# Attention scores on the four 64 x 64 quarters of TensorE's array, read straight from the queries

## The chip, the cores and the metric

The kernel runs on one core of one Trainium2 chip. The metric is the device time of one execution in microseconds (us); the time of a kernel is the median of its runs.

## The reference

One inference step of a one-layer streaming encoder on 576 tokens: 512 of a new stream (the prompt) and 64 of a running one (the sample). A normed input is projected once; half of the heads are attention, half a linear recurrence; both go through one output projection, and a mixture of experts follows. The change touches the attention only. It has 8 query heads of 64 features in two groups of four; each group shares one of two key/value heads. Queries go in blocks of 64 tokens, each of which sees the 128 keys before it and its own 64, with a bias by distance and a learned sink in the softmax:

```python
s = jnp.einsum('bcqhgd,bckhd->bhgcqk', qb, kw) * (A_HEAD_DIM ** -0.5)
s = s - slopes[:, :, None, None, None] * dist
m = jnp.maximum(jnp.max(s, axis=-1, keepdims=True), sink_l)
p = jnp.exp(s - m)
denom = jnp.sum(p, axis=-1, keepdims=True) + jnp.exp(sink_l - m)
o = jnp.einsum('bhgcqk,bckhd->bcqhgd', p / denom, vw)
```

All data is fp32.

## The kernel before

The program is written out by hand, engine by engine, with semaphores; nothing reorders it. The tokens make nine chunks of 64 (NCHUNK). Before the attention the projections for the forget gates, keys, values and queries run. The queries are in qa: 128 partitions by 4 by 576, where partition half b holds the features of kv head b's queries and index m is the query's number in its group. The keys are in kT, 128 partitions (again half b for kv head b) by tokens.

The attention then runs in slots s = 0, 1, 2, ... On TensorE a slot is: one or two projections of what the recurrence needs (the fillers: "i", "b", "g"; `project`, L1733 to L1735), `scores(s)` (L1779), `turn_p(s - 1)` (transposes of the probabilities, L1794 and L1795), `attend(s - 2)` (L1816 and L1819). VectorE adds the bias and takes the maxima in `softmax_head` (L1204 to L1211), ScalarE exponentiates (L925, L927), VectorE normalises in `softmax_tail` (L1219 to L1222) and copies the turned probabilities and the outputs (L1231, L1235). Between them VectorE and ScalarE split weights of the next projection into two parts (`low`, L1111, and `high`, L854).

A score matmul contracts 128 partitions, which hold the features of both kv heads. So GpSimd makes block-diagonal queries in qbd first (L732): for chunk c and each m the 64 queries of kv head 0 stand in the upper left 64 x 64 block, those of kv head 1 in the lower right one, and the rest is zero. qbd has two parities; for chunk c >= 2 GpSimd waits for scores(c - 2) (L729). `scores` then runs four matmuls of 128 x 128 weights by 64, 128 or 192 keys (chunk 0 has 64, chunk 1 128, the other seven 192), one for each m, into two PSUM banks. A row of the result is (kv head, query token), a column (m, key). The bias has its slopes by partition half and m, the sink the same (sink_bc, two small loads on SP's queue), and `attend` picks the 64 rows of a kv head out of each m (`probs`, L1811).

attend writes the two halves of the output partitions with 64-column weights, one kv head each. Recurrence steps later in the program use halves too: L1866 contracts 64 partitions, with the other 64 in the next matmul and another bank; L1889 writes 64 output partitions of 128. L2085, in the experts, has 32-column weights on four quarters of the columns.

Of the kernel before, what the change touches and what calls it, by code (L numbers as in the profile page):

```python
# [24 lines left out]
ALU = mybir.AluOpType  # L25
# [6 lines left out]
P = 128  # L32
# [6 lines left out]
CHUNK = 64  # L39
NCHUNK = TOK // CHUNK  # L40
WINDOW = 128
HEADS, KV, HD = 8, 2, 64
GROUP = HEADS // KV
# [77 lines left out]
def program(nc, io):  # L121
    ctx = ExitStack()
    with ctx:
# [36 lines left out]
        sink_bc = place("sink_bc", [P, GROUP])  # L160
# [46 lines left out]
        kT = place("kT", [P, SEQ + WINDOW + DEC])  # L207
        V_at = cursor[0]
        V = place("V", [P, 6, KVW])
        bias = place("bias", [P, GROUP, WINDOW + CHUNK])  # L210
        qbd_at = cursor[0]
        qbd = place("qbd", [P, 2, GROUP, P])
        s_buf = place("s_buf", [P, 2, GROUP, 2 * P])
        pt_at = cursor[0]
        pt = place("pt", [P, 2, 2, GROUP * P])
# [193 lines left out]
        def wait_emptied(eng, kinds):  # L409

            for who, s in (("act", proj_act), ("dve", proj_dve)):
                last = [emptied[n][1] for k in kinds for n in of_kind[k] if emptied[n][0] == who]
                if last:
                    eng.wait_ge(s, max(last))
# [73 lines left out]
        def _(sp):  # L488
# [31 lines left out]
            w_group(1)  # L520
            for b in range(KV):
                sp.dma_start(sink_bc[b * CHUNK:(b + 1) * CHUNK, :],
                              io["sink"][b * GROUP:(b + 1) * GROUP].partition_broadcast(CHUNK)).then_inc(small_in, 16)
            sp.dma_start(ng_bc[:, :], io["ng"].partition_broadcast(P)).then_inc(small_in, 16)
# [115 lines left out]
        def _(pool):  # L640
            done = [0]

            def chain(ins):

                done[0] += 1
                ins.then_inc(pool_chain, 1)
                pool.wait_ge(pool_chain, done[0])
# [52 lines left out]
            chain(pool.tensor_tensor(base, base, bias[:, 0, :], ALU.subtract))  # L700
            for b in range(KV):
                for m in range(GROUP):
                    slope = 2.0 ** (-8.0 * (m + GROUP * b + 1) / HEADS)
                    rows = slice(b * CHUNK, (b + 1) * CHUNK)
                    chain(pool.tensor_scalar(bias[rows, m, :], base[rows, :], -slope, None, ALU.mult))
            pool.sem_inc(bias_ready, 1)
# [17 lines left out]


            wait_emptied(pool, "q")
            for c in range(NCHUNK):
                if c >= 2:
                    pool.wait_ge(scores_ready, c - 1)  # L729
                for b in range(KV):  # L730
                    rows = slice(b * HD, (b + 1) * HD)
                    pool.tensor_copy(qbd[rows, c % 2, :, b * CHUNK:(b + 1) * CHUNK],  # L732
                                     qa[rows, :, c * CHUNK:(c + 1) * CHUNK]).then_inc(qbd_ready, 1)

                    pool.wait_ge(qbd_ready, KV * c + b + 1)

# [948 lines left out]
        def _(pe):  # L1685
# [84 lines left out]
            def scores(c):  # L1770
                lo, hi, _, start = window(c)
                pe.wait_ge(qbd_ready, KV * (c + 1))
                if c == 0:
                    wait_emptied(pe, "k")
                    pe.wait_ge(cache_taken, 1)
                else:
                    pe.wait_ge(scores_taken, c)
                for m in range(GROUP):
                    last = pe.matmul(ps[:, 2 + m // 2, (m % 2) * 2 * P + lo:(m % 2) * 2 * P + hi], qbd[:, c % 2, m, :],  # L1779
                                     kT[:, start:start + hi - lo], start=True, stop=True)  # L1780
                last.then_inc(scores_ready, 1)
# [16 lines left out]
            def attend(c):  # L1798
# [12 lines left out]
                def probs(part, rows, b):  # L1811
                    return pt[rows, c % 2, part, :].rearrange("p (m b q) -> p m b q", m=GROUP, b=KV)[:, :, b, :]

# [331 lines left out]
```

## Time and profile before

| | |
|---|---|
| time, median of 3 runs | 495.05 us (494.01, 495.05, 495.76) |
| span of the profiled execution, first to last instruction | 489.9 us |
| median less span | 5.15 us |
| TensorE busy | 440.4 us, 90% |
| VectorE, ScalarE, GpSimd busy | 250.1, 156.5, 91.9 us |
| TensorE in the chain that ends last | 78% |
| score matmuls (L1779) | 72 in the trace, 88.4 to 157.9 us |
| copies into qbd (L732) | 18, 8.0 us busy |

The profile gives no device time of its own execution beside the span, so 5.15 us is taken for what lies around the span. All marks are us from the span's start. A program matmul of fp32 data appears twice in the trace. Matmuls overlap: a matmul's duration is longer than the distance to the next. In the chain of waits the pieces don't overlap, so there a piece is what the group adds to the path.

### The profile page before, as it was taken

Reading aid. Unit: us, or ns where it says so; the run is one execution under the profiler, and the core shown is the slowest. Engines: PE = TensorE matmul, PEld = TensorE weight load, DVE = VectorE, ACT = ScalarE, POOL = GpSimd, SP = SyncE. Lnnn points to the kernel's source line nnn. Section 1 sums busy time; section 2 is a strip of 40 time slices with the busy share of each in tenths; the row PEclk is TensorE's granted clock in tenths of the full one; section 3 lists DMA queues with packets and bytes.
Section 4 is the critical chain, followed back from the end, with each engine's and each line's share of the span. In section 5 each row is a group of like instructions: output and inputs, shape, how many; then the busy total and the mean of one; then the engine's idle time right before and its main releaser. Section 6 shows DMA issues by size and latency. Waiting matters only on the chain.

```text
span 489.9 us, 7956 instructions
## 1 busy us (share of the span) xinstructions
PE 440.4 (90%) x3093; PEld 304.1 (62%) x3093; DVE 250.1 (51%) x597; ACT 156.5 (32%) x355; POOL 91.9 (19%) x156
## 2 busy tenths in 40 slices
PE   6999899999999999999999989799999999998200
PEld 5879799887999678778888868333333433433000
DVE  4877715378568436776756468333312112111086
ACT  6664540375244653832413230111011111111021
POOL 4239100201000001010100023201211122122044
PEclk9999999999999999999999995999999999999755
DMA  8905401303000940051011099999999999950394
GB/s 299 224 16 174 172 9 26 146 1 137 36 2 9 255 153 1 22 173 44 0 44 66 1 349 418 343 415 343 397 372 399 424 413 417 416 212 34 122 343 180
DMA packets 31823, 93.18 MB, mean 190 GB/s; under 512 B 8969, under 2 KB 12177, under 8 KB 25649
## 3 DMA queue, kind: packets, MB, share of 16 engines
q1 hardware_dynamic: 27728, 82.81, 46.4%
q0 software_dynamic: 4064, 9.97, 5.3%
q8 instruction: 19, 0.31, 0.3%
q14 instruction: 12, 0.09, 0.1%
HBM read 85.75 MB, written 11.80 MB: 199 GB/s over the span
## 4 chain that ended last, share of the span: by engine, by line
PE 78%; DVE 10%; DMA 6%; ACT 3%; issue 1%; POOL 1%; SPq 0%; POOLq 0%; DVEq 0%; ACTq 0%
PE ps L2085 17%; PE ps L2064 8%; PE ps L1733 8%; PE ps L1735 7%; PE ps L1734 7%; PE ps L1946 3%; PE ps L2039 3%; PE ps L1948 3%; PE ps L1947 3%; DMA pair<-y_pairs 2%; DVE x L1664 2%; PE ps L1971 2%; DMA h_rows<-s_buf 1%; PE ps L1779 1%; ACT s_buf L927 1%
## 5 line engine op out<-in xcount | busy, mean ns | idle before, releaser
L2085 PE MATMUL ps<-we_gu,xT 128*32 128x512 f32 x768 | 84.9, 594 | 0.7 <-ACT xT L1038 0.6
L2085 PEld LDWEIGHTS ps<-we_gu,xT 128*32 128x32 f32 x768 | 24.5, 110 | 52.3 <-issue 50.2
L1733 PE MATMUL ps<-hT_hi,w_hi 128*128 128x288 f32 x160 | 48.5, 303 | 1.6 <-DVE w_lo_q L1108 0.8
L2064 PE MATMUL ps<-we_d,hhT 128*32 128x512 f32 x384 | 43.5, 592 | 1.3 <-DVE hhT L1649 1.3
L1640 DVE TENSOR_TENSOR hh<-sg,ps 128x256 f32<-128x256 f32 x12 | 5.1, 421 | 70.3 <-ACT sg L1054 70.3
L1733 PE MATMUL ps<-w_hi,hT_hi 128*128 128x512 f32 x96 | 38.8, 405 | 0.1
L1734 PE MATMUL ps<-w_lo,hT_hi 128*128 128x512 f32 x96 | 37.5, 390 | 0.0
L1733 PEld LDWEIGHTS ps<-hT_hi,w_hi 128*128 128x128 f32 x160 | 30.1, 188 | 5.0 <-issue 2.5
L1054 ACT ACTIVATE sg<-ps 128x256 f32<-128x256 f32 x12 | 4.6, 384 | 86.6 <-PE ps L2085 86.6
L2064 PEld LDWEIGHTS ps<-we_d,hhT 128*32 128x32 f32 x384 | 13.0, 110 | 29.0 <-issue 29.0
L854 ACT ACTIVATE w_hi<-ring,g_col 128x512 fp32r<-128x512 f32 (+1 forms) x48 | 28.7, 678 | 0.1
L1735 PE MATMUL ps<-hT_hi,w_lo 128*128 128x288 f32 x96 | 28.3, 295 | 0.0
L1111 DVE SCALAR_TENSOR_TENSOR w_lo<-ring,g_col,w_hi 128x512 fp32r<-128x512 f32 (+1 forms) x40 | 25.4, 701 | 0.0
L1625 DVE COPY y<-ps 128x512 f32<-128x512 f32 x12 | 8.3, 692 | 33.4 <-PE ps L2064 33.4
L1947 PE MATMUL ps<-w_lo,mix_hi 128*128 128x512 f32 x64 | 25.0, 390 | 0.0
L1734 PE MATMUL ps<-hT_lo_a,w_hi 128*128 128x288 f32 x80 | 23.6, 295 | 0.0
L1734 PE MATMUL ps<-hT_lo_b,w_hi 128*128 128x288 f32 x80 | 23.6, 295 | 0.0
L732 POOL COPY qbd<-qa 64x256 f32<-64x256 f32 x18 | 8.0, 444 | 80.6 <-PE ps L1779 44.7
L663 POOL TENSOR_SCALAR ms<-osq 128x4 f32<-128x4 f32 (+1 forms) x5 | 1.0, 193 | 110.6 <-ACT logf L956 110.6
L1733 PEld LDWEIGHTS ps<-w_hi,hT_hi 128*128 128x128 f32 x96 | 18.0, 188 | 5.7 <-issue 1.2
L2039 PEld LDWEIGHTS ps<-ident,xg 128*128 128x128 f32 x104 | 12.6, 194 | 13.1 <-issue 10.1
L1734 PEld LDWEIGHTS ps<-w_lo,hT_hi 128*128 128x128 f32 x96 | 18.1, 188 | 3.2
(389 smaller groups left out, 957.7 us busy)
## 6 DMA issues: line engine op xcount, KB each, us to landing
we_gu<-in_w_gate SPq DMA_DIRECT2D x16, 1024.0 KB, 9.2
we_gu<-in_w_up SPq DMA_DIRECT2D x16, 1024.0 KB, 11.0
we_d<-in_w_down SPq DMA_DIRECT2D x16, 1024.0 KB, 10.5
ring<-in_w_in SPq DMA_DIRECT2D x4, 2048.0 KB, 7.9
pair<-y_pairs SPq DMA_DIRECT2D x8, 512.0 KB, 7.6
ring<-in_w_in SPq DMA_DIRECT2D x3, 1024.0 KB, 8.2
x_first<-in_x_p SPq DMA_DIRECT2D x4, 512.0 KB, 9.8
x<-in_x_p SPq DMA_DIRECT2D x4, 512.0 KB, 3.7
```

What stands on the lines that cost most here:

```text
L854: act.activation(w_split(k, w_high(k, c)), w_raw(k, c), ACT.Copy, scale=gain).then_inc(w_hi_done, 1)
L1111: ins = dve.scalar_tensor_tensor(out, w_raw(k, c), g1_col[:, c:c + 1], hi, ALU.mult, ALU.subtract)
L1664: dve.scalar_tensor_tensor(x[0:r, t, :], pair[0:r, t, i * D:(i + 1) * D], gates[0:r, i, t:t + 1], x[0:r, t, :], ALU.mult, ALU.add).then_in ...
L1733: pe.matmul(out, stationary[0], moving[0], start=c == 0, stop=False)
L1734: pe.matmul(out, stationary[0], moving[1], start=False, stop=False)
L1735: last = pe.matmul(out, stationary[1], moving[0], start=False, stop=c == KC - 1)
L1946: pe.matmul(out, mix_hi[:, c, 0:r], w_h, start=c == 0, stop=False)
L1947: pe.matmul(out, mix_hi[:, c, 0:r], w_l, start=False, stop=False)
L1948: last = pe.matmul(out, mix_lo[:, c, 0:r], w_h, start=False, stop=c == KC - 1)
L2039: last = pe.transpose(ps[:, 1 + half, (c % 4) * P:(c % 4 + 1) * P], xg[:, b, c:D:KC], ident[:, :])
L2064: last = pe.matmul(ps[cols, 4 + 2 * (b % 2) + half, :], hhT[:, f, cols], we_d[u][:, f, 512 * half:512 * half + 512], start=f == 0, stop=f ...
L2085: last = pe.matmul(ps[cols, 0, :], xT[:, c, cols], we_gu[u][:, :, c, :], start=c == 0, stop=c == KC - 1)
```

## The change

qbd is no longer filled. `scores` reads qa itself and runs eight matmuls per chunk, each with 64 x 64 weights. The row half of the array (contracted partitions) is the kv head b. The column half (output partitions) is `side`: query heads m = 0, 1 of each group go to partitions 0 to 63, m = 2, 3 to partitions 64 to 127. A row of the result is now (side, query token), a column (2 b + n, key) with m = 2 side + n; kv head b has PSUM bank 2 + b of its own. Bias slopes, sinks and the picking in `probs` follow the new order. GpSimd's 18 copies and their waits go; scores(0) waits for the emptied queries itself, later chunks only for scores_taken.

```diff
-            for b in range(KV):
-                sp.dma_start(sink_bc[b * CHUNK:(b + 1) * CHUNK, :],
-                              io["sink"][b * GROUP:(b + 1) * GROUP].partition_broadcast(CHUNK)).then_inc(small_in, 16)
+            for side in range(2):
+                sp.dma_start(sink_bc[side * CHUNK:(side + 1) * CHUNK, :],
+                              io["sink"].rearrange("(b h n) -> h b n", b=KV, h=2)[side].partition_broadcast(
+                                  CHUNK)).then_inc(small_in, 16)
...
-            for b in range(KV):
-                for m in range(GROUP):
-                    slope = 2.0 ** (-8.0 * (m + GROUP * b + 1) / HEADS)
-                    rows = slice(b * CHUNK, (b + 1) * CHUNK)
-                    chain(pool.tensor_scalar(bias[rows, m, :], base[rows, :], -slope, None, ALU.mult))
+            for side in range(2):
+                for j in range(GROUP):
+                    slope = 2.0 ** (-8.0 * (j // 2 * GROUP + 2 * side + j % 2 + 1) / HEADS)
+                    rows = slice(side * CHUNK, (side + 1) * CHUNK)
+                    chain(pool.tensor_scalar(bias[rows, j, :], base[rows, :], -slope, None, ALU.mult))
...
-            wait_emptied(pool, "q")
-            for c in range(NCHUNK):
-                if c >= 2:
-                    pool.wait_ge(scores_ready, c - 1)
-                for b in range(KV):
-                    rows = slice(b * HD, (b + 1) * HD)
-                    pool.tensor_copy(qbd[rows, c % 2, :, b * CHUNK:(b + 1) * CHUNK],
-                                     qa[rows, :, c * CHUNK:(c + 1) * CHUNK]).then_inc(qbd_ready, 1)
-
-                    pool.wait_ge(qbd_ready, KV * c + b + 1)
...
             def scores(c):
                 lo, hi, _, start = window(c)
-                pe.wait_ge(qbd_ready, KV * (c + 1))
                 if c == 0:
                     wait_emptied(pe, "k")
+                    wait_emptied(pe, "q")
                     pe.wait_ge(cache_taken, 1)
                 else:
                     pe.wait_ge(scores_taken, c)
-                for m in range(GROUP):
-                    last = pe.matmul(ps[:, 2 + m // 2, (m % 2) * 2 * P + lo:(m % 2) * 2 * P + hi], qbd[:, c % 2, m, :],
-                                     kT[:, start:start + hi - lo], start=True, stop=True)
+                for n in range(GROUP // 2):
+                    for b in range(KV):
+                        feats = slice(b * HD, (b + 1) * HD)
+                        for side in range(2):
+                            last = pe.matmul(
+                                ps[side * CHUNK:(side + 1) * CHUNK, 2 + b, n * 2 * P + lo:n * 2 * P + hi],
+                                qa[feats, 2 * side + n, c * CHUNK:(c + 1) * CHUNK],
+                                kT[feats, start:start + hi - lo], start=True, stop=True)
                 last.then_inc(scores_ready, 1)
...
                 def probs(part, rows, b):
-                    return pt[rows, c % 2, part, :].rearrange("p (m b q) -> p m b q", m=GROUP, b=KV)[:, :, b, :]
+                    return pt[rows, c % 2, part, b * GROUP * CHUNK:(b + 1) * GROUP * CHUNK].rearrange(
+                        "p (n h q) -> p h n q", n=2, h=2)
```

On TensorE, at a chunk with 192 keys, before (ps is PSUM, s_buf the probabilities, pt their transposes; the size is the output's):

```order
L1729 MATMUL ps<-w_hi_87,hT_both 128x512
L1779 MATMUL ps<-kT,qbd 128x192 [waits scores_taken,qbd_ready]
L1779 MATMUL ps<-kT,qbd 128x192 x3
L1794 MATMUL ps<-ident,s_buf 128x128 [waits pt_act,pt_dve,p_ready]
L1795 MATMUL ps<-ident,s_buf 128x128
```

The same place on TensorE after, where line numbers of this engine have moved:

```order
L1719 MATMUL ps<-w_hi_87,hT_both 128x512
L1772 MATMUL ps<-kT,qa 64x192 [waits scores_taken]
L1772 MATMUL ps<-kT,qa 64x192 x7
L1789 MATMUL ps<-ident,s_buf 128x128 [waits pt_act,pt_dve,p_ready]
L1790 MATMUL ps<-ident,s_buf 128x128
```

Eight matmuls with 64 output partitions stand where four with 128 stood, with one wait less; nothing around them has moved.

On GpSimd, at the end of its constants, before (slot_val is a constant for the routing, osq a sum for the recurrence's norm):

```order
L722 IOTA slot_val 128x10 [waits pool_chain]
L732 COPY qbd<-qa 64x4x64 [waits proj_dve]
L732 COPY qbd<-qa 64x4x64 [waits qbd_ready] x3
L732 COPY qbd<-qa 64x4x64 [waits scores_ready,qbd_ready]
L732 COPY qbd<-qa 64x4x64 [waits qbd_ready]
```

The same place on GpSimd after:

```order
L723 IOTA slot_val 128x10 [waits pool_chain]
L664 TENSOR_SCALAR ms<-osq 128x4 [waits osq_ready]
L665 TENSOR_TENSOR ro<-ms,neghalf 128x4 [waits pool_chain]
L664 TENSOR_SCALAR ms<-osq 128x4 [waits osq_ready]
L665 TENSOR_TENSOR ro<-ms,neghalf 128x4 [waits pool_chain]
```

The copies are gone and GpSimd goes on to the norms at once.

## Rows read from the trace of the kernel before

**Rows 1.** The page: shares of the chain of waits by engine.

```profile
PE 78%; DVE 10%; DMA 6%; ACT 3%; issue 1%; POOL 1%; SPq 0%; POOLq 0%; DVEq 0%; ACTq 0%
```

**Rows 2.** Busy time by stretch (us of the span), each engine, clock, DMA.

```profile
95.00:120.00 25.00, 24.28 (x132) 19.25 (x131) 20.02 (x49) 14.57 (x42) 4.04 (x8) 1.00 0.09 28
120.00:160.00 40.00, 40.00 (x294) 35.90 (x292) 27.76 (x69) 15.50 (x49) 1.58 (x4) 1.00 0.13 44
```

**Rows 3.** Waits: engine, line, releaser: total us, times, longest.

```profile
PE ps L2039 <- DMA xg<-h_rows,table_tok: 2.8, 1, 2.8
...
PE ps L1794 <- DVE s_buf L1222: 0.7, 1, 0.7
...
PEld ps L1794 <- DVE s_buf L1222: 1.6, 2, 1.0
```

**Rows 4.** Chain of waits, attention: start, length, engine, line, instructions in the piece.

```profile
88.60 0.84 PE ps L1779 x8
89.44 0.29 PE ps L1733
89.72 0.23 PE ps L1734
...
94.98 0.91 PE ps L1779 x8
...
118.44 0.33 PE ps L1794
119.53 0.58 PE ps L1816 x4
...
156.96 1.31 PE ps L1779 x8
...
164.34 0.33 PE ps L1794
...
166.59 0.43 PE ps L1733
...
172.88 0.58 PE ps L1819 x4
```

**Rows 5.** Timeline of VectorE: start, length, instruction [idle before it].

```profile
103.59 0.95 DVE L1204 TENSOR_TENSOR s_buf<-ps,bias 128x768 f32<-128x768 f32 x1
...
112.28 0.94 DVE L1204 TENSOR_TENSOR s_buf<-ps,bias 128x768 f32<-128x768 f32 x1
...
158.29 0.96 DVE L1204 TENSOR_TENSOR s_buf<-ps,bias 128x768 f32<-128x768 f32 x1 [0.53 <-PE ps L1779]
```

**Rows 6.** GpSimd's copies, group on the page: busy, mean ns | idle before, releaser.

```profile
L732 POOL COPY qbd<-qa 64x256 f32<-64x256 f32 x18 | 8.0, 444 | 80.6 <-PE ps L1779 44.7
```

**Rows 7.** Chain of waits behind the attention: halves, whole array, quarters of columns.

```profile
190.93 1.02 PE ps L1889 x8
...
212.63 1.05 PE ps L1889 x16
...
224.54 0.89 PE ps L1861 x8
225.43 1.09 PE ps L1866 x16
226.52 1.02 PE ps L1957 x8
...
288.81 0.89 PE ps L1957 x8
...
311.52 7.07 PE ps L2085 x64
```

**Rows 8.** Timeline of SP's queue, and the reading of cache_k by TensorE.

```profile
6.07 7.35 SPq L522 DMA_DIRECT2D sink_bc<-in_sink x2
...
23.37 0.43 SPq L532 DMA_DIRECT2D kout<-in_cache_k x1
...
L1759 PEld LDWEIGHTS ps<-ident,kout x1: 138/138/138, 40.4 to 40.4; 128*128 128x128 f32 x1
```

## The prediction

> **What bounds the kernel now.** I read the page first, then the busy time by stage, then the chain of waits around the attention, then the lists of waits. TensorE makes 78% of the chain that ends last [rows 1]. For the change the stage counts: the attention's nine score steps lie between 88 and 158 us, and there TensorE is busy for 24.28 of 25 us, then 40.00 of 40 us, at a granted clock of 1.00 [rows 2]. So a microsecond that TensorE saves here is a microsecond of the stage, except where it already waits. It waits at two places only, both times at the turn of the probabilities (L1794) for VectorE's L1222: its weight loads stood idle there for 1.6 us in two waits, the longest 1.0, and its matmuls for 0.7 [rows 3]. The chain shows where [rows 4]: after scores(1) at 94.98 it runs through VectorE and ScalarE to 118.44, and after scores(8) at 156.96 to 164.34. Elsewhere in the stage it is TensorE.
>
> Within the first of these stretches VectorE does not wait for scores(2) or scores(3): its L1204 at 103.59 and at 112.28 follows the splitting of weights (L1111) with no idle time [rows 5]. So that stretch starts from the moment scores(1) is there, and the speed of scores(2) to scores(4) doesn't count in it.
>
> GpSimd's copies into qbd take 444 ns each, 18 of them, 8.0 us in all, and the engine spends 44.7 us waiting for the scores in front of them [rows 6]. TensorE never appears as waiting for them: its waits in this stage are those of [rows 3], with no GpSimd in them. **Removing the copies is worth 0** by itself; the filler projection between the last query group and scores(0) covers the first pair, and the other parity of the buffer the rest. What stands behind the copies on GpSimd waits for sums of the recurrence (osq_ready), so nothing of it comes sooner.
>
> **The price of scores before.** Each program matmul is two in the trace. Eight of 192 columns take 1.30 us, 0.1625 each; eight of 128 columns 0.91; eight of 64 columns 0.84, and then the projection behind starts with 0.29 in place of 0.23, so 0.90 [rows 4].
>
> **The price after.** Eight program matmuls of 64 x 64 stand in place of four of 128 x 128, so 16 in the trace on four quarters, four per quarter. Three things are to be priced: how many run at once, what the switch into and out of quarters costs, and what a round takes.
>
> How many at once: L1889 writes one column half in its first call, 8 matmuls in 1.02 us, and both halves in the next, 16 in 1.05 us [rows 7]. Two column halves run together at nearly no extra cost. L1866 does it with row halves and two PSUM banks: 16 matmuls of 128 columns in 1.09, where 8 whole ones (L1861) take 0.89. And four column quarters run together: L2085 has 64 matmuls of 512 columns in 7.07 us, 0.110 each, while 512 columns at the rate above are 0.433 for one [rows 7]. No row has row and column halves at once. I take four at once, because both kinds of halving are free by themselves here; the other end is one at a time.
>
> The switch in: L1816 does two rounds of 256 columns, 2 x 0.217 = 0.433, in 0.58 [rows 4]: 0.15. The switch out: L1957 takes 1.02 behind L1866 and 0.89 where no switch is in front [rows 7]: 0.13 before transposes; a projection behind L1819 starts with 0.43 in place of 0.23 [rows 4]: 0.20. Attend already pays these two; scores now pays them again, since the turn of p between the two stays on the whole array. The Trainium skill, TensorEngine Tiling (Array Packing), Key Properties, says that a change of tiling mode drains the engine; the trace agrees, with the 0.13 to 0.20 above.
>
> The sums, with 0.02 for the four starts one behind the other:
>
> - A step of 192 columns: 0.15 + 4 x 0.1625 + 0.02 + 0.13 = 0.95 against 1.30, **0.35 less**. Its result is there after 0.15 + 0.65 + 0.02 = 0.82 against 1.30, 0.48 earlier.
> - scores(0), 64 columns: with 128 weight columns each matmul took 0.105 (0.84 / 8) there, twice what its stream of 64 columns would take at the rate above (0.054), so the load sets it; half the weight columns give 0.053. I take 0.06 for a round: 0.15 + 4 x 0.06 + 0.02 + 0.20 = 0.61 against 0.90, 0.29 less.
> - scores(1), 128 columns: the result after 0.15 + 4 x 0.11 + 0.02 = 0.61 against 0.91, 0.30 earlier.
>
> What of this reaches the end: up to turn_p(3) only scores(0) and scores(1) count, 0.29 + 0.30 = 0.59; TensorE arrives there earlier still and its wait grows from 0.7 to some 1.6. Then scores(5), (6) and (7) lie on TensorE, 3 x 0.35 = 1.05. At turn_p(8) VectorE ended last, so scores(8) counts with its result, 0.48; VectorE is free for it, it waits 0.53 in front of that L1204 [rows 5]. Together **2.1 us**.
>
> Behind the attention I see nothing that gives it back. TensorE's waits there are for VectorE and ScalarE in chains that start from its own matmuls, and for the gather (2.8 us) [rows 3]; the expert weights and stores are issued at TensorE's or VectorE's progress, so they move along.
>
> The other edits cost nothing: the bias is built with as many instructions, softmax and the copies of p have the same sizes, the moving operand of attend still has runs of 64 columns. sink_bc is fetched as two pieces a row, 256 pieces of 8 bytes in place of 128 of 16, ahead of all the small loads on SP's queue. The issue of the two takes 7.35 us now; doubled it would push the issue of cache_k from 23.37 to 30.7, and TensorE reads it at 40.4 [rows 8]. That cover is left. scores(0) now waits itself for the emptied queries, which GpSimd waited for so far; as TensorE didn't wait for GpSimd there, it won't wait for that either.
>
> The forecast goes by the profiled execution: 489.9 - 2.1 = 487.8 of span. What lies around the span, 5.15 us to the median of 495.05, is kept: **492.95, said as 493.0**. A spread of 0.9 either way holds the medians' own scatter (494.01 to 495.76) and 0.1 for each step.
>
> **Rivals.**
> One at a gate: the 16 matmuls, or their weight loads, pass singly. The shortest mean in these rows is 0.056 (16 in 1.05 less 0.15) [rows 7], and quarters want 0.041. Then a step of 192 columns is 0.15 + 16 x 0.056 + 0.13 = 1.18, 0.12 less; its result after 1.05, 0.25 earlier; scores(0) is 1.25, 0.35 more; scores(1) 0.14 later. Sum -0.35 - 0.14 + 0.36 + 0.25 = 0.1: 494.9. For it: no stretch is denser. Against it: in L1889 the stream of 128 columns itself explains 0.056. TensorE: Matmul & The Clock Gate, Part 2, of the Trainium skill gives some 62 ns for the sequencer to decode a matmul; by that the 16 take 0.99, the sums come to 0.4 slower, 495.5, as an estimate from that page. No row here shows it. 0.16.
>
> The slower side: rows and columns don't combine, and quarters run two at a time. A step is then 0.15 + 8 x 0.1625 + 0.13 = 1.58, 0.28 more, scores(1) comes 0.12 later and scores(8) 0.15 later, scores(0) gains 0.07: 1.04 slower, 496.1. One at a time, 16 x 0.1625, a step is 1.58 more; scores(0) 0.41, scores(1) 1.0, scores(8) 1.45: 7.6 slower, 502.6. It decides from a round of 0.255 on, (1.30 - 0.28) / 4, where forecast has 0.1625. For it: no row has both halvings. 0.06 for two at a time, 0.03 for one.
>
> Hidden anyway: the gain is taken up by a later wait that doesn't move, the gather before the experts above all. Then 495.05. For it: 2.8 us of wait there, with stores beside weight loads. Against: they move with TensorE. 0.08.
>
> That the change doesn't do what it says is out: the order of its instructions shows the copies gone and 64 x 64 matmuls in place.
>
> **How the numbers follow.** Forecast 0.67, gate 0.16, two at a time 0.06, one at a time 0.03, hidden 0.08. A measurement of this kernel can tell some 0.3% from none, 1.5 us. Of the forecast's 0.67 some 0.55 lies beyond 1.5 us and 0.12 within; the gate, two at a time and hidden lie within, all but 0.02 of them. So faster 0.55, same 0.40, slower 0.05. The range goes from the forecast's far end, 491.8, to 495.4, which takes in most of gate and hidden and leaves out a little under 2 in 10.
>
> **What would show it.** In the profile after: 144 matmuls at the scores' line, 16 a step, a step of 192 columns some 0.8 long in the chain, where it has 1.30 now; 1.05 would speak for the gate, 1.45 for two at a time. GpSimd has no copies in the attention. TensorE's wait at turn_p(3) grows to about 1.6. The attention's end (the last L1819, 172.88 [rows 4]) comes 2.1 earlier and every mark behind it too; if a wait before the experts grows by the same, it was hidden. The prediction is wrong if a score step is no shorter, or if the wait at turn_p(3) doesn't grow.

## The result and the profile after

| | before | changed |
|---|---|---|
| time, median (lowest to highest) | 494.02 us (493.55 to 495.76, 5 runs) | 491.85 us (490.47 to 492.53, 5 runs) |
| ratio, 95% interval | | 0.9939 (0.9919 to 0.996) |
| span of the profiled execution | 489.9 us | 490.6 us |
| TensorE busy | 440.4 us | 440.4 us |
| score matmuls in the trace | 72 | 144 (16 a step) |
| GpSimd's copies into qbd | 18, 8.0 us | none |

The changed kernel is faster by 2.0 to 4.0 us (the interval, of 494). The two spans say the opposite, 489.9 against 490.6, and TensorE is busy for the same 440.4 us in both; the rows below show where the gain goes in these two executions. First the attention. Busy time of the two stretches, changed kernel, columns as in [rows 2]:

```profile
95.00:120.00 25.00, 23.45 (x165) 16.38 (x158) 20.55 (x49) 14.67 (x42) 0.00 (x0) 1.00 0.15 48
120.00:160.00 40.00, 40.00 (x329) 33.77 (x330) 28.64 (x74) 16.60 (x56) 0.00 (x0) 1.00 0.14 43
```

TensorE's busy time falls by 0.83 in the first stretch (24.28 in [rows 2]) and is full in the second, as before: there it saves time by arriving earlier. The granted clock stays at 1.00. TensorE's waits at the turn of the probabilities in the changed kernel (now L1789, for VectorE's L1212), against 0.7 and 1.6 in [rows 3]:

```profile
PEld ps L1789 <- DVE s_buf L1212: 2.4, 2, 1.9
...
PE ps L1789 <- DVE s_buf L1212: 1.6, 1, 1.6
```

The chain of waits through the attention of the changed kernel, start, length, engine and line; the pieces answer to those of [rows 4]:

```profile
88.65 0.39 PE ps L1772 x16
89.04 0.43 PE ps L1723
...
94.71 0.64 PE ps L1772 x16
...
117.64 0.33 PE ps L1789
...
126.45 0.81 PE ps L1772 x16
127.26 0.26 PE ps L1789
...
162.01 0.33 PE ps L1789
...
170.56 0.58 PE ps L1815 x4
```

scores(0) with the first projection behind it takes 0.39 + 0.43 = 0.82 where it took 0.84 + 0.29 = 1.13. scores(1) has its result after 0.64, before 0.91. A step of 192 columns takes 0.81 and the first turn behind it 0.26. turn_p(3) starts at 117.64 against 118.44, turn_p(8) at 162.01 against 164.34, and the last piece of attend at 170.56 against 172.88: the stage ends 2.32 earlier, and as TensorE started its scores 0.05 later in this execution, the stage is 2.37 shorter. VectorE's reading of the last scores, changed kernel, to lay beside [rows 5]:

```profile
155.97 0.96 DVE L1194 TENSOR_TENSOR s_buf<-ps,bias 128x768 f32<-128x768 f32 x1 [0.18 <-PE ps L1772]
```

It comes 2.32 earlier too (158.29 in [rows 5]). The trace has the same lead, 2.31 or 2.32, at the marks up to the router at 291 us. Behind that it is given back in this execution: some 0.6 in the router, where the clock fell sooner (0.50 at 292 to 294, before 1.00), so that the gather lands at 308.38 against 310.12, and the rest in two places more. The chain at the first block of experts, changed kernel: the gather, eight turns of its rows, 64 matmuls of gate and up:

```profile
302.26 6.07 DMA xg<-h_rows,table_tok
...
308.38 1.62 PE ps L2035 x8
310.00 8.17 PE ps L2081 x64
```

Those 64 took 7.07 from 311.52 on before [rows 7]. They end at 318.17 against 318.59: 0.42 is left of 2.32. Busy time and granted clock (the column behind PE's count) of TensorE there, changed kernel:

```profile
306.00:308.00 2.00, 0.06 (x1) 1.00 0.86 291
308.00:310.00 2.00, 1.62 (x12) 0.73 0.45 90
310.00:312.00 2.00, 2.00 (x12) 0.50 0.90 369
```

TensorE ended its filler matmuls at about 306, sat idle until the gather landed at 308.4, and then ran at half of its clock up to 312. At half clock the same matmuls are busy for longer, so busy time that the scores save comes back there. In the profile of before it had been idle as well (nothing at 308 to 310), and ran on at 1.00.

The other place is the end of the program, where the experts' results are stored and read back. The piece of the chain for the last read, before and then changed:

```profile
463.43 8.29 DMA pair<-y_pairs
```

```profile
464.90 12.64 DMA pair<-y_pairs
```

The changed kernel's stores start 0.46 earlier (457.88 against 458.34), its last read takes 12.64 in place of 8.29, and VectorE's last instruction on the pairs starts at 485.96 against 485.28, 0.68 later. So the two profiled executions differ in things that the diff doesn't touch, and the first experiment asks whether they belong to the change.

### The profile page after: what moved, and what is told of

Read it like the earlier page. It is cut to its first block, busy times and chain, and to the rows that moved or that the text cites. A ratio compares the mean times of both kernels' runs of the same rounds, so it can differ in the third digit from the quotient of the medians.

```text
span 490.6 us, 8066 instructions
## 1 busy us (share of the span) xinstructions
PE 440.4 (90%) x3165; PEld 298.9 (61%) x3165; DVE 249.9 (51%) x597; ACT 156.4 (32%) x355; POOL 83.1 (17%) x138
## 4 chain that ended last, share of the span: by engine, by line
PE 79%; DVE 9%; DMA 5%; ACT 3%; issue 1%; SPq 1%; POOL 1%; POOLq 0%; DVEq 0%; ACTq 0%
PE ps L2081 17%; PE ps L2060 8%; PE ps L1723 8%; PE ps L1725 7%; PE ps L1724 7%; PE ps L1942 3%; PE ps L2035 3%; PE ps L1944 3%; PE ps L1943 3%; DMA pair<-y_pairs 3%; PE ps L1967 2%; ACT s_buf L917 1%; DVE w_lo_q L1098 1%; DMA xg<-h_rows,table_tok 1%; PE ps L1862 1%
## 5 line engine op out<-in xcount | busy, mean ns | idle before, releaser
L2081 PE MATMUL ps<-we_gu,xT 128*32 128x512 f32 x768 | 86.0, 600 | 0.4 <-ACT xT L1028 0.4
L1034 ACT ACTIVATE y<-ps 128x512 f32<-128x512 f32 x12 | 7.2, 597 | 39.1 <-PE ps L2060 39.1
```

Of the source, the lines that this page charges most:

```text
L2081: last = pe.matmul(ps[cols, 0, :], xT[:, c, cols], we_gu[u][:, :, c, :], start=c == 0, stop=c == KC - 1)
```

## Experiments

The time of the kernel before in the comparisons: 493.61 us for e1 to e4 (17 runs, 492.33 to 494.75), 494.03 for e5 to e8 (23 runs), 493.72 for e9 to e12 (24 runs). Single executions of one kernel scatter by some 2 us, so beside the medians each profile is read by the length of its attention: from the start of the last matmul ahead of scores(0) to the start of the last matmul of attend.

| kernel | attention, us | to the kernel before |
|---|---|---|
| before; e12 (untouched there) | 84.87; 84.89 | 0 |
| changed; e1; e7 and e11 (untouched there) | 82.50; 82.47; 82.50, 82.51 | -2.37 |
| e2, quarters and copies | 84.44 | -0.43 |
| e9, e5: the same with 8, 16 filler matmuls | 82.92, 84.51 | -1.95, -0.37 |
| e3, whole array, copies for two chunks | 84.57 | -0.30 |
| e10, quarter by quarter | 82.69 | -2.18 |
| e6, whole array, attend first | 83.10 | -1.77 |
| e4, e8: quarters, attend first | 79.72, 79.71 | -5.15, -5.16 |

The profiles of kernels that are alike in this stage agree within 0.04 us, where their times differ by 2. This is the measure of the change, and by it the change is worth 2.37 us.

### e1: the changed kernel once more

> The changed kernel once more, unaltered, timed beside the one before. Theory: the attention is 2.3 us shorter and nothing behind it depends on the change, so the ratio is 0.9953 (2.3 of 494.5) and the mark of the last L1815 lies at about 170.6 again, 2.3 ahead of before. Rival: more than the attention has changed, something behind it is shorter too; then the ratio stays near 0.994 (3 us) and the last L1815 is still only 2.3 ahead. A second rival: the step at the start of the experts, which cost 1.1 us in the first profile because TensorE's granted clock was at half there, belongs to the change; then the first group of L2081 takes 8.2 us again and not 7.07.

No edit. 490.77 us (490.14 to 491.59), ratio 0.9945 (0.9924 to 0.9966). The chain at the first block of experts, in this execution:

```profile
308.55 0.73 PE ps L2035 x4
...
309.95 7.07 PE ps L2081 x64
```

The same kernel, no less idle time ahead of it (2.8 us for the gather, 2.3 in the first profile), and here the block took 7.07. The last read at the end took 8.17, so VectorE's last instruction on the pairs comes 1.70 earlier than before. The half clock at the experts comes without the change too: of the fourteen profiles here, eleven have TensorE waiting 2.3 to 3.1 us for this gather, and in eight of them the block took 7.60 to 9.04, two of these (e3 and e6) with scores on the whole array; in the other three (before, e1 and e2) it took 7.07. It is something that some executions have, worth 1.1 us in the first profile.

### e2: four quarters, but the copies stay

```diff
+            wait_emptied(pool, "q")
+            for c in range(NCHUNK):
+                if c >= 2:
+                    pool.wait_ge(scores_ready, c - 1)
+                for b in range(KV):
+                    rows = slice(b * HD, (b + 1) * HD)
+                    pool.tensor_copy(qbd[rows, c % 2, :, b * CHUNK:(b + 1) * CHUNK],
+                                     qa[rows, :, c * CHUNK:(c + 1) * CHUNK]).then_inc(qbd_ready, 1)
...
             def scores(c):
+                pe.wait_ge(qbd_ready, KV * (c + 1))
```

The 18 copies are made and waited for as before, and nothing reads them.

> The quarters, but GpSimd makes its 18 copies into qbd as before and TensorE still waits for them; nobody reads qbd. Theory: the copies cost VectorE time, 0.14 us in L1101 and 0.14 in L1212 before turn_p(3), because both engines were at work then. With the copies back VectorE's last weight split before scores(3) or its L1212 for chunk 3 is longer again, in sum 0.1 to 0.4, turn_p(3) starts at 117.75 to 118.05 in place of 117.64 and the attention is 1.9 to 2.2 shorter than before in place of 2.32. Rival: the 0.28 came with the quarters themselves (VectorE and ScalarE reading PSUM while TensorE writes less); then turn_p(3) stays at 117.64 and the attention at 2.32. The times differ by 0.3 at most, below what they can tell.

493.33 us (490.99 to 496.53), ratio 0.9997 (0.9975 to 1.002): with the copies left in, nothing of the gain can be measured. turn_p(3) came 0.41 later than in the changed kernel, at the far end of what was expected, but the stage was 1.94 longer, where 0.1 to 0.4 was expected. VectorE's splits of weights ahead of scores(3), and the last part of softmax, in this kernel:

```profile
109.19 3.02 DVE L1112 SCALAR_TENSOR_TENSOR w_lo<-ring,g_col,w_hi 128x512 fp32r<-128x512 f32 x4
...
117.09 1.01 DVE L1223 TENSOR_SCALAR s_buf<-s_buf,small 128x192 f32<-128x192 f32 x4
```

The four splits take 3.02, in the changed kernel 2.73. Two of them run beside GpSimd's copies here, which start at 110.07, earlier in VectorE's row than before, since the scores that release them are earlier. A third split, at 102.49, lies on a copy as well and took 884 ns in place of 746, which makes up the 0.41. That is the smaller part. Busy time by stretch of this kernel (all engines, then the granted clock):

```profile
116.00:118.00 2.00, 0.19 (x8) 0.00 (x0) 1.25 (x6) 1.24 (x5) 0.79 (x2) 1.00 0.73 164
118.00:120.00 2.00, 1.84 (x8) 1.57 (x8) 1.97 (x4) 0.72 (x1) 0.00 (x0) 0.53 1.05 408
120.00:122.00 2.00, 2.00 (x10) 0.72 (x10) 1.66 (x6) 1.42 (x5) 0.00 (x0) 0.62 1.06 400
```

TensorE was busy for 0.19 of 2 us ahead of turn_p(3), and then ran at about half clock up to 122. Its chain shows the price, two groups of attend(2) that take 0.58 each in the changed kernel:

```profile
120.12 1.05 PE ps L1824 x4
121.17 0.76 PE ps L1827 x4
```

So the faster scores lengthen TensorE's wait, the copies lengthen it a little more, and behind the longer wait the clock is lower. The changed kernel also waits there (1.6 us), and in its two profiles the clock held. Whether idle time was the cause, or the copies, or the transfers of 400 GB/s that run beside, is for e5 and e9.

### e3: the kernel before, with copies for the first two chunks only

```diff
-            for c in range(NCHUNK):
-                if c >= 2:
-                    pool.wait_ge(scores_ready, c - 1)
+            for c in range(2):
...
-                pe.wait_ge(qbd_ready, KV * (c + 1))
+                pe.wait_ge(qbd_ready, KV * min(c + 1, 2))
```

Scores on the whole array; only the copies for the first two chunks are made, so those from chunk 2 on are not computed from their own queries.

> The kernel before, in which GpSimd fills qbd for chunks 0 and 1 only: the later chunks use those queries again, so the scores from chunk 2 on are left wrong. The matmuls are the whole ones of before. Theory: of the 2.32 us some 0.28 belongs to the copies alone: L1111 and L1222 before turn_p(3) are 0.137 and 0.141 shorter, turn_p(3) starts 0.28 earlier than 118.44, so at 118.16, and the last L1819 at 172.6. Rival: the copies cost nothing, the marks stay at 118.44 and 172.88. The marks in the attention decide; the time behind it may differ with the routing.

494.47 us in its one run. VectorE in the kernel before, at the same two places, and GpSimd beside it:

```profile
109.48 2.87 DVE L1111 SCALAR_TENSOR_TENSOR w_lo<-ring,g_col,w_hi 128x512 fp32r<-128x512 f32 x4
...
117.24 1.15 DVE L1222 TENSOR_SCALAR s_buf<-s_buf,small 128x192 f32<-128x192 f32 x4
```

```profile
111.21 1.40 POOL L732 COPY qbd<-qa 64x256 f32<-64x256 f32 x2 [6.83 <-PE ps L1779]
117.85 0.88 POOL L732 COPY qbd<-qa 64x256 f32<-64x256 f32 x2 [5.24 <-PE ps L1779]
```

And VectorE in e3, where nothing runs on GpSimd:

```profile
109.50 2.74 DVE L1109 SCALAR_TENSOR_TENSOR w_lo<-ring,g_col,w_hi 128x512 fp32r<-128x512 f32 x4
...
117.13 1.01 DVE L1220 TENSOR_SCALAR s_buf<-s_buf,small 128x192 f32<-128x192 f32 x4
```

2.87 to 2.74 and 1.15 to 1.01: without the copies both groups are 0.13 to 0.14 shorter, and turn_p(3) starts 0.25 earlier (118.19 against 118.44), and the stage is 0.30 shorter. This is the part of the change that the prediction put at nothing, by itself and with the old scores. The single instructions show it as well: in the trace of before the fourth split, at 111.47, takes 884 ns where its neighbours take 746, and the fourth part of softmax, at 117.93, 455 where they take 315; both lie on a copy. The copies suffer too, 595 and 744 ns there, 398 where VectorE leaves them alone. Not every overlap costs VectorE: the split at 102.93 kept its 741 while the copy that started inside it, at 103.23, took 692. The Trainium skill (SBUF — State Buffer, "SBUF: two separate sides") says that VectorE and GpSimd share one pair of ports under an exclusive lock, so that of two instructions that both want it the one that starts first holds it and the other is blocked. The trace agrees in kind, as instructions of both engines run longer where they meet; in size an instruction of VectorE lost 0.14 us to a copy that takes 0.4 by itself.

### e4 and e6: attend ahead of the turn, with quarters and without

```diff
+                if 2 <= s < NCHUNK + 2:
+                    attend(s - 2)
                 if 1 <= s <= NCHUNK:
                     turn_p(s - 1)
-                if 2 <= s < NCHUNK + 2:
-                    attend(s - 2)
```

TensorE's wait for softmax now stands behind work that is ready. e4 does this to the changed kernel, e6 to the kernel before.

> The quarters, with attend(s - 2) put ahead of turn_p(s - 1) in each slot, so that it follows the scores while the array is still in parts. Theory: one switch out and one in are saved a slot, 0.28 us, and on the path that is slots 5 to 8, 1.1 us; attend(2) also runs in the 1.6 us in which TensorE waits in front of turn_p(3), which gives 1.2 more; the wait of 0.2 before turn_p(8) goes too. Together 2.5 us less than the changed kernel, the last L1815 at about 168.1, a ratio of 0.990 to before. Rival: ScalarE's and VectorE's copies of the turned probabilities now come later and hold up the exponentials or attend; then the gain in slots 5 to 8 is taken back by waits at attend and the whole is under 1.3 us.

> The kernel before, with its block-diagonal queries and copies, and only the order in a slot changed: attend(s-2) ahead of turn_p(s-1). Theory, that the order takes away TensorE's waits for VectorE's softmax whatever form the scores have: the waits at turn_p(3) and turn_p(8) shrink from 0.7 and 1.0 to about 0, but TensorE then bounds every slot, so the gain is what was idle, 1 to 2 us: 492.2, ratio 0.997. Rival, that the order paid only because the shorter scores had made TensorE wait longer (1.6 us at turn_p(3)): the same as before, 493.6, ratio 1.000, with the wait moved to another instruction.

e4: 489.77 us (488.26 to 490.29), ratio 0.9913 (0.989 to 0.9935); the stage 2.78 shorter than in the changed kernel, where 2.5 was expected. e6: 492.32 us (490.91 to 494.21), ratio 0.9968 (0.9948 to 0.9987); the stage 1.77 shorter than before, about what TensorE's weight loads had idled there (1.6 in [rows 3]), and no wait of its matmuls for VectorE at L1794 is left. So the order is worth something by itself, and the rival is out; but with quarters it is worth 1.0 more. e4's chain at scores(5) and at scores(6), with attend behind them:

```profile
124.98 0.81 PE ps L1772 x16
125.79 0.43 PE ps L1812 x4
126.22 0.58 PE ps L1815 x4
126.80 0.26 PE ps L1789
...
134.18 0.81 PE ps L1772 x16
134.99 0.58 PE ps L1812 x4
135.57 0.58 PE ps L1815 x4
```

The first matmuls of the two groups of L1812, in TensorE's timeline of e4:

```profile
125.62 0.60 PE L1812 MATMUL ps<-pt,V 64*64 64x256 f32 x4
...
134.92 0.65 PE L1812 MATMUL ps<-pt,V 128*64 128x256 f32 x4
```

e6's chain at scores(5), with attend behind it:

```profile
126.23 1.30 PE ps L1779 x8
127.53 0.58 PE ps L1816 x4
128.11 0.58 PE ps L1819 x4
```

The first group of attend takes 0.58 behind the whole array, and behind quarters 0.43 at scores(5) but 0.58 again at scores(6). The weights differ: attend contracts 64 partitions in one of its two groups (64 x 64, the same quarters as the scores) and 128 in the other (128 x 64), and the order of the two changes from chunk to chunk. At scores(5) the group of quarters comes first, and no switch is paid in front of it; the group of 128 x 64 behind it pays 0.15, as does the one behind scores(6). So a switch from quarters to halves of the columns is paid here, and only the same split of the array goes on without one. The turn pays its switch out in e4 as in the changed kernel (0.26). The switch out ahead of the projections goes in every slot of e4: they start with 0.13 behind the turn, where the changed kernel has 0.33 behind attend. That makes 0.20 a slot, and 0.35 where the quarters of attend come first: from scores(5) to scores(8) e4 gains 0.90 on the changed kernel (28.64 against 27.74), e6 0.18 on the kernel before (29.70 against 29.52). The two switches that the prediction charged to each step of scores are there, and an order that needs fewer gets some of them back.

### e5 and e9: the copies, with TensorE kept busy

```diff
             def turn_p(c):
+                if c == 3:
+                    stay_busy(16)
```

e2 with idle matmuls (128 x 128, float32, into a free bank) ahead of turn_p(3); e9 has 8 in place of 16.

> The kernel with four quarters and GpSimd's 18 copies, and ahead of TensorE's waits at turn_p(3) sixteen idle 128x128 matmuls into bank 7 (0.107 us each, 1.7 us: as long as the 2.0 us wait there without them, less the wait's last part). Theory, that the copies cost 0.4 us at turn_p(3) through VectorE and that the rest of what they cost was the lower clock after the longer wait: the granted clock at 118-122 us is 1.00 instead of 0.53 and 0.62, attend(2) runs at 0.58 and 0.43 a group as in the changed kernel, the last attend stands 0.3 to 0.5 us behind that of the changed kernel, and the time is 491.2 to 491.7. Rival, that something other than the idle time lowered the clock (the transfers at 400 GB/s that run there, or the copies themselves): the clock is 0.5 to 0.6 at 118-122 again, the last attend is 2 us late, the time 493.

> The kernel with four quarters and GpSimd's 18 copies again, with eight instead of sixteen idle 128x128 float32 matmuls ahead of turn_p(3). One of them took 0.23 us in the run with sixteen (3.7 us in all, which by itself made turn_p(3) 1.8 us later), so eight take 1.7 to 1.9 us and fit into the 2.0 us of idle time. Theory, that the clock after that idle time is what the copies cost beyond 0.4 us: granted clock 1.00 at 118-122, turn_p(3) at 118.1 to 118.4, last attend at 170.2 to 170.5 on the changed kernel's scale (0.3 to 0.6 late), 491.2 to 491.7, ratio 0.995. Rival, that the lower clock has another cause: 0.5 to 0.6 there again and the last attend 2 us late, 493.3.

e5: 492.35 us (491.3 to 494.65), ratio 0.9973 (0.9952 to 0.9993). The clock is 1.00 from 114 to 124, but the filler was too long: the chain has 3.77 us for the 16 program matmuls, more than the wait, and turn_p(3) came 2.0 later than in the changed kernel by that alone. So e5 tells the clock and not the time. e9: 491.37 us (489.96 to 492.83), ratio 0.9949 (0.9927 to 0.9971). Busy time by stretch in e9:

```profile
116.00:118.00 2.00, 2.00 (x20) 1.86 (x16) 1.31 (x7) 1.18 (x5) 0.79 (x2) 1.00 0.70 167
118.00:120.00 2.00, 2.00 (x17) 1.25 (x16) 1.97 (x4) 1.32 (x2) 0.00 (x0) 1.00 1.05 410
```

and its chain at attend(2), 0.58 again:

```profile
119.19 0.58 PE ps L1826 x4
119.77 0.58 PE ps L1829 x4
```

Same copies, same transfers (410 GB/s), TensorE busy in place of idle: the clock stays at 1.00, the stage is 0.42 longer than in the changed kernel where e2's was 1.94 longer, and the median is 2.0 us under e2's, at intervals that do not meet. So with the copies and the transfers in place the idle time decides on the clock here, by one profile of each kernel and by the medians, and the lower clock was most of what the copies cost in e2.

### e10: quarter by quarter

```diff
-                for n in range(GROUP // 2):
-                    for b in range(KV):
-                        feats = slice(b * HD, (b + 1) * HD)
-                        for side in range(2):
+                for b in range(KV):
+                    feats = slice(b * HD, (b + 1) * HD)
+                    for side in range(2):
+                        for n in range(GROUP // 2):
```

Both program matmuls of a quarter stand behind each other.

> The changed kernel with its eight matmuls of a step issued quarter by quarter (both of a quarter behind each other) instead of round by round. If a quarter starts its next matmul as soon as it is free and the four run beside each other in any order: 0.65 us from the first start to the last end as now, and 491. If matmuls start in order and one that waits for its quarter holds back those behind it: the second matmul of the first quarter waits for a round of 0.163 and so on, 5 rounds instead of 4 per pass pair or more, 0.8 to 1.3 us a step, turn_p(3) 0.2 to 0.6 later, last attend 1 to 3 us later, 492 to 494.

492.06 us in its one run, the stage 0.19 longer. The step at scores(5) in its chain:

```profile
126.30 0.83 PE ps L1772 x16
```

0.83 against 0.81. In the trace the four quarters start 13 ns apart in place of 7, and again every 0.163 us: four at once, whichever order they are issued in. That a matmul that waits for its quarter holds back those behind it, 0.8 to 1.3 us a step, is out in the main: the step grew by 0.02.

### e7, e8, e11, e12: more idle matmuls ahead of the experts

```diff
-            for _ in range(30):
+            for _ in range(42):
                 pe.matmul(ps[:, 3, 0:2 * P], decay_m[:, 0, :], decay_m[:, :, :], start=True, stop=True)
```

e7: the changed kernel with 42. e8: e4 with 42. e11 and e12: the changed kernel and the one before with 66.

> The changed kernel with 42 instead of 30 idle matmuls ahead of the experts. Theory, that part of the run to run scatter of the changed kernel (490.1 to 492.5) is whether the first block of experts starts at half clock after TensorE's 2.3 to 3 us idle ahead of it: the first block takes 7.07 us at a granted clock of 1.00 at 310-314, and the time is 490.2 to 490.6, ratio 0.993. Rival, that the clock there doesn't depend on those matmuls: 490.8, ratio 0.9945, with a scatter as before, or slower if the added 1.3 to 2.5 us delay the first block.

> The changed kernel with attend(s-2) ahead of turn_p(s-1) and 42 idle matmuls ahead of the experts. Theory, that both gains stand beside each other: last attend at 167.0, first block of experts 7.07 us instead of 8.5, 489.0, ratio 0.9905. Rival, that the order alone gives 0.9913 and the idle matmuls nothing: 489.8; or that the shift of 2.8 us moves the wait for the gather of the first block to where the transfers let it in no earlier: 490.5.

> The changed kernel with 66 instead of 30 idle matmuls ahead of the experts, so that TensorE has next to no idle time before the gather of the first block lands (2.3 to 3.0 us in the profiles so far). Theory, that this idle time is what lets the clock fall to half in the first block of experts: granted clock 1.00 at 308-314 and the block in 7.1 us; the time 489.9 to 490.4, ratio 0.992, beside 0.9945 for the changed kernel. Rival, that the matmuls only delay the block where the gather lands early: 490.8 to 491.5.

> The kernel before with 66 instead of 30 idle matmuls ahead of the experts. Theory, that what the change brings is the 2.3 us of the attention, and that whether the first block of experts runs at half clock is a matter of its own: this kernel stands 2.3 us behind the changed kernel with 66, so 492.2 to 492.7, ratio 0.997 to the kernel before. Rival, that the change owes a part of its 2.9 us to the place of that wait: the difference between the two kernels with 66 is under 1.5 or over 3.5 us.

| | time, us | ratio to before | clock 310-312 | first block |
|---|---|---|---|---|
| e7, changed, 42 | 490.2 (489.56 to 491.76) | 0.9925 (0.9896 to 0.9954) | 0.50 | 8.41 |
| e8, e4's order, 42 | 487.98 (486.72 to 489.31) | 0.9878 (0.9847 to 0.991) | 1.00 | 7.07 |
| e11, changed, 66 | 491.66 (490.41 to 493.79) | 0.9961 (0.9943 to 0.9979) | 1.00 | 7.07 |
| e12, before, 66 | 494.31 (493.54 to 495.92) | 1.0013 (0.9996 to 1.003) | 1.00 | 7.07 |

With 42 the changed kernel still sat idle until the gather landed at 308.4 and fell to half clock in the profile: e7's theory falls, and its median is inside the scatter of e1. In e8 the 42 took 7.78 us and left no wait for the gather, and the clock held; its median is 1.0 under what was expected. With 66 there was no idle time left either, and the clock held in both kernels. But the matmuls themselves then stood in the way, as the chain of e11 shows:

```profile
300.69 9.95 PE ps L2065 x66
...
311.78 7.07 PE ps L2081 x64
```

The block starts at 311.78, 1.8 later than in the first profile of the changed kernel; 0.7 of that this execution was late already at scores(0), so the filler takes some 1.1. That is as much as the clock gives back there, and the rival of e11 was right in kind (491.66, where it said 490.8 to 491.5). The use of the pair is another: both kernels with 66 ran this block at 1.00 in their profiles, and their medians stand 494.31 - 491.66 = 2.65 us apart, close to the 2.38 between the two stages.

e8 is the fastest of all: 0.9878 of the kernel before, where the change alone has 0.9939 and 0.9945, at intervals that do not meet. It is the change, attend ahead of the turn, and the first block at full clock. How much of it is the 42 matmuls isn't settled: e4 and e8 were not timed in one comparison, and their intervals overlap.

## Why the prediction came out as it did

**What bounds the stage: right.** TensorE with two waits; VectorE not waiting for scores(2) and scores(3). In the changed kernel scores(3) lets VectorE start at 111.61 with no idle time in front, as in [rows 5].

**Four at once, the switches, the step: right in size.** 0.81 in the chain for 0.82; steps of 192 columns follow each other 0.35 sooner, as said. scores(0) gave 0.31 for 0.29, and up to VectorE's reading of scores(1) 0.58 for 0.59 (95.38 against 95.91, and 0.05 of start). For scores(5) to scores(8) the sum had 1.05 + 0.48 = 1.53; from turn_p(3) to VectorE's reading of scores(8) the lead grows from 0.80 to 2.32, 1.52. The gate is out, and two at a time and one at a time with it: the trace has the 16 starts of a step within 0.56 us, 0.037 apart on average. The 62 ns a matmul that the Trainium skill gives for decoding without hardware help (TensorE: Matmul & The Clock Gate, Part 2) didn't bound this stream; the measurement decides.

One reading under this was wrong: "no row has row and column halves at once". Attend has them, in the trace of the kernel before:

```profile
L1816 PE MATMUL ps<-pt,V x28: 376/403/431, 119.5 to 172.5; 128*64 128x256 f32 x16, 64*64 64x256 f32 x12
```

These groups of four with 64 x 64 weights, two quarters of one row half, take 0.58 as those with 128 x 64 do. So two quarters at once, and the price of a switch between two splits of the array, stood in the trace; four at once did not.

**"Removing the copies is worth 0": wrong, and this is the step of the sum that failed.** The working looked for a wait of TensorE or VectorE on GpSimd, found none, and stopped. The copies cost in another way: VectorE's instructions beside them ran longer, 884 for 746 ns and 455 for 315, and both instructions lie on the chain to turn_p(3). So 0.14 + 0.14, 0.27 by the marks, belongs in the sum: 0.58 + 0.27 + 1.52 = 2.37 for the 2.1 that was said. e3 has this term nearly alone, 0.30, and in e2 three splits beside copies made 0.41 of it. It was to be seen in the trace of before: one row for the least, middle and largest duration of the splits would have shown 746, 746 and 884.

**The wait at turn_p(3): right in size, its consequence not thought of.** It grew to 1.6, as said. But a longer wait isn't always free. In e2 TensorE idled there a little longer, the clock was 0.53 behind it, and 1.5 us more were lost. In the profiles of the changed kernel the clock held; with the copies left in, no gain could be measured. The edit that was put at 0 stands between 0.9997 and 0.9945.

**"Behind the attention I see nothing that gives it back", and "every mark behind it" 2.1 earlier: not as said.** All of it is there at 291 us. At the end of the first block of experts 0.42 is left in the first profile and 1.57 in e1 (317.02 against 318.59). In the first what takes it is mostly TensorE's clock in that block; in e1 it went in the router's matmuls, where the clock fell sooner (0.51 at 290 to 292, in the profile of before 1.00). A wait that doesn't move is not in it: the gather landed at 308.38 and 308.55 against 310.12, so it moves along, and "hidden" fails by its own mechanism. The last 1.1 of the first profile went in the read at the end, which in e1 was as short as before (8.17 against 8.29). The medians stand 2.2 us apart in the first comparison and 2.8 in e1's, around the stage's 2.37, so by the medians the changed kernel loses no more there than the kernel before; single profiles can't tell that. Why the clock holds in one execution and falls in the next stays open.

**Sink, bias, emptied queries: right.** The fetch of cache_k is issued at 23.61, before at 23.37 [rows 8]; the issue of the two pieces of sink_bc took 7.23, no longer than before.

**5.15 us around the span: wrong.** Later runs come with both numbers: 492.53 us has a span of 490.6, and a run of the kernel before of 494.15 one of 492.4. What lies around a span is 1.7 to 2.1 in all but three of the runs, which have 2.5 to 2.7. The profiled execution of before was a quick one, some 491.7 us; the other 3.3 us were the scatter of this kernel between executions. For the working of the gain that did not matter, for the time it did: 493.0 was set on a median of 495.05 that stood 1.0 to 1.4 above the later ones of the same kernel. So the forecast lies 1.15 above the measured 491.85, of which 1.03 is that base, and 0.1 what the change itself did more than was said, by the medians. Beside the 494.02 of the kernel before, 493.0 leaves a gain of 1.0, and 2.17 was measured: in the time the base was the larger miss, in the gain of the stage the copies. By the ratio the gain is 2.0 to 4.0 us, and 2.1 sits at the lower end of that. That 2.1 stands so near the 2.17 of the medians is in part luck, as the stage gave 2.37 and the medians scatter by more than the difference.

## What to carry to other kernels

Work on an engine that nobody waits for can still cost: before it is put at zero, look whether a neighbour's instructions run longer beside it (least against largest duration of one line). An edit that brings the bounding engine earlier to a wait lengthens its idle time there, and the clock behind it can take the gain; ready work put ahead of the wait shortens it (1.6 to 0.9 us at turn_p(3) in e4) and adds to the gain (0.9945 to 0.9913 here). Where executions scatter by more than the gain, measure the stage that was edited, from a mark ahead of it to one behind, and the medians; two spans can have the wrong sign.

## What the runs showed of the hardware

- A split of weights (128 x 512) and a part of softmax (128 x 192) on VectorE, float32 in SBUF, each ran 0.14 us longer where a 64 x 256 copy on GpSimd lay beside them, and the copy up to 0.39 us longer (398 ns alone, 788 in e2).
- In e2 TensorE was busy for 0.19 of 2.0 us ahead of turn_p(3), and the granted clock was 0.53 and 0.62 in the next two stretches; with filler in that time it was 1.00. In the changed kernel, waiting 1.6 us there, it stayed at 1.00. Ahead of the experts TensorE waited 2.3 to 3.1 us in eleven profiles, and the clock was at half in the block behind it in eight of them; in the three without a wait (e8, e11, e12) it held. What decides among the eleven these runs don't show.
- Four 64 x 64 quarters ran at once with float32, a round of 192 columns each 0.163 us, starts 7 ns apart, 13 when issued quarter by quarter. From quarters to quarters no switch was paid (0.43 for attend's 64 x 64 group behind the scores in e4), from quarters to 128 x 64 it was (0.58), and from 128 x 64 to 64 x 64 too (0.58).
